# Hybrid decoder layer on eight cores: rotary tables built in the pooling stage, two expert loads issued behind the routing

## What was changed

The tables of all 2048 positions are built by the same operations in the pooling stage, five steps behind each tile, into two buffers of 2048 columns. The sine is taken at the end of that stage, by one operation on ScalarE for each table. The rotation stage has no table work, and reads slices of the two buffers. The loads of experts 2 and 3 are issued behind the barrier that ends the routing, ahead of the expert loop, in place of the last steps of the stage of the output projection; experts 0 and 1 stay where they were.

```diff
@@ pooling stage @@
+        cs_all = cv(R3, 0, 2048)
+        sn_all = cv(R3, 2048, 2048)
+        t_posi = cv(R1, 2048, 512, I32)
...
+        tab_thunks = []
+        for tb_ in range(4):
+            tbs_ = slice(tb_ * 512, (tb_ + 1) * 512)
+            tab_thunks.append(lambda tbs_=tbs_: P.dma("sp", lambda e: e.dma_start(out=t_posi, in_=pos[:, tbs_].partition_broadcast(128)), writes=["posi"]))
+            tab_thunks.append(lambda: P.op("dve", lambda e: e.tensor_copy(out=t_posf, in_=t_posi), reads=["posi"], writes=["posf"]))
+            for dst_, key_, off_ in ((sn_all, "sn_all", 0.0), (cs_all, "cs_all", 0.25)):
+                d_ = dst_[:, tbs_]
+                tab_thunks.append(lambda off_=off_: P.op("dve", lambda e: e.tensor_scalar(out=t_rr, in0=t_posf, scalar1=invf[:, 0:1], scalar2=off_, op0=ALU.mult, op1=ALU.add),
+                                                         reads=["posf", "invf"], writes=["rr"]))
...
+                tab_thunks.append(lambda d_=d_, key_=key_: P.op("dve", lambda e: e.tensor_tensor(out=d_, in0=t_rr, in1=t_nf, op=ALU.add), reads=["rr", "nf"], writes=[key_]))
@@ for tile in range(NT), behind the pooling matmuls @@
+            for _ in range(5):
+                if tab_thunks:
+                    tab_thunks.pop(0)()
@@ behind the tiles, ahead of the barrier @@
+        while tab_thunks:
+            tab_thunks.pop(0)()
+        P.op("act", lambda e: e.activation(out=sn_all, in_=sn_all, func=AF.Sin, scale=TWO_PI), reads=["sn_all"], writes=["sn_all"])
+        P.op("act", lambda e: e.activation(out=cs_all, in_=cs_all, func=AF.Sin, scale=TWO_PI), reads=["cs_all"], writes=["cs_all"])
@@ rotation stage @@
-        def table_thunks(tb):
...
-            P.op("dve", lambda e: e.tensor_tensor(out=rt1[cb], in0=pb(ba), in1=csb[tp_], op=ALU.mult),
-                 reads=["pb%d" % ba, "cs%d" % tp_, "qb%d" % cb], writes=["rt1%d" % cb])
-            P.op("dve", lambda e: e.tensor_tensor(out=rt2[cb], in0=pb(bb), in1=snb[tp_], op=ALU.mult),
-                 reads=["pb%d" % bb, "sn%d" % tp_], writes=["rt2%d" % cb])
+            P.op("dve", lambda e: e.tensor_tensor(out=rt1[cb], in0=pb(ba), in1=cs_all[:, tbs], op=ALU.mult),
+                 reads=["pb%d" % ba, "qb%d" % cb], writes=["rt1%d" % cb])
+            P.op("dve", lambda e: e.tensor_tensor(out=rt2[cb], in0=pb(bb), in1=sn_all[:, tbs], op=ALU.mult),
+                 reads=["pb%d" % bb], writes=["rt2%d" % cb])
...
-        for f_ in table_thunks(0):
-            f_()
-        pend_tab = []
         for u in range(len(units) + 1):
             if u < len(units):
                 tb, which, h = units[u]
-                if which == 0 and h == 0:
-                    if tb + 1 < 4:
-                        pend_tab = table_thunks(tb + 1)
-                    if tb < 2:
-                        ada_chunk(10 + tb)
+                if which == 0 and h == 0 and tb < 2:
+                    ada_chunk(10 + tb)
                 u_s0(u)
             if u >= 1:
                 u_s1(u - 1)
-            for _ in range(3):
-                if pend_tab:
-                    pend_tab.pop(0)()
@@ stage of the output projection @@
-            if NT <= step < NT + 2 * EG:
+            if NT <= step < NT + EG:
                 load_expert(step - NT, step - NT, extra=["catT", "woutg", "woutgA", "woutgB"])
@@ ahead of the expert loop @@
         NG = NE // EG
+        for i in range(EG):
+            load_expert(EG + i, EG + i)
```

More of the change, by code:

```diff
@@ L409, in build_nc @@
         load_win(4, wslot[1], "ws1")
+        cs_all = cv(R3, 0, 2048)
+        sn_all = cv(R3, 2048, 2048)
+        t_posi = cv(R1, 2048, 512, I32)
+        t_posf = cv(R1, 2560, 512)
+        t_rr = cv(R1, 3072, 512)
+        t_nf = cv(R1, 3584, 512)
+        t_ni = t_posi
+        tab_thunks = []
[7 more added lines that the diff above has]
+                                                         reads=["posf", "invf"], writes=["rr"]))
+                tab_thunks.append(lambda: P.op("dve", lambda e: e.tensor_copy(out=t_ni, in_=t_rr), reads=["rr", "posf"], writes=["posi"]))
+                tab_thunks.append(lambda: P.op("dve", lambda e: e.tensor_copy(out=t_nf, in_=t_ni), reads=["posi"], writes=["nf"]))
+                tab_thunks.append(lambda: P.op("dve", lambda e: e.tensor_tensor(out=t_rr, in0=t_rr, in1=t_nf, op=ALU.subtract), reads=["rr", "nf"], writes=["rr"]))
+                tab_thunks.append(lambda: P.op("dve", lambda e: e.tensor_single_scalar(out=t_nf, in_=t_rr, scalar=0.5, op=ALU.is_gt), reads=["rr"], writes=["nf"]))
+                tab_thunks.append(lambda: P.op("dve", lambda e: e.tensor_tensor(out=t_rr, in0=t_rr, in1=t_nf, op=ALU.subtract), reads=["rr", "nf"], writes=["rr"]))
+                tab_thunks.append(lambda: P.op("dve", lambda e: e.tensor_single_scalar(out=t_nf, in_=t_rr, scalar=-0.5, op=ALU.is_lt), reads=["rr"], writes=["nf"]))
+                tab_thunks.append(lambda d_=d_, key_=key_: P.op("dve", lambda e: e.tensor_tensor(out=d_, in0=t_rr, in1=t_nf, op=ALU.add), reads=["rr", "nf"], writes=[key_]))
         p_tok = [cv(R3, TB + 4096 + i * 512, 512) for i in range(2)]
@@ L464, in build_nc @@
         load_win(1, wslot[1], "ws1")
[L465 to L472, removed]
+        qdec = cv(R3, 14080, 512, F32, "p (h c) -> p h c", h=4)
         qb = [cv(R3, TB + 4096 + i * 256, 256, BF16) for i in range(2)]
```

## The computation

```python
def reference(x, c, positions, ...):           # x (8, 2048, 1024); one sequence for each core
    ang = positions[..., None] * inv_freq      # (8, 2048, 64)
    cos, sin = jnp.cos(ang), jnp.sin(ang)
    shift1, scale1, gate1, shift2, scale2, gate2 = split(silu(c) @ w_ada + b_ada, 6)
    u = layer_norm(x) * (1 + scale1) + shift1
    q, k, v, g, p = split(u @ w_in, 5)         # 512 columns each; 4 heads of 128
    qr, kr = rotary(q, cos, sin), rotary(k, cos, sin) * 128 ** -0.5
    r = group_norm(retention(qr, kr, v)) * ret_gn_w        # chunks of 128
    pool_out = (multi_scale_pool(p) @ w_pool) * pool_scale
    mix = concat([silu(g) * r, pool_out]) @ w_out
    x = layer_norm(ALPHA * x + gate1 * mix, ln1_w, ln1_b)
    u2 = layer_norm(x) * (1 + scale2) + shift2
    y = hier_moe(u2, ...)                      # 32 gated-MLP experts (1024 -> 256 -> 1024), top-1 group, top-2 inside it
    return layer_norm(ALPHA * x + gate2 * y, ln2_w, ln2_b)
```

## The kernel as it stood

| what | value |
| --- | --- |
| time, median of 2 runs | 2427.08 us (2421.19 to 2432.97) |
| the profiled execution's own time | 2413.33 us |
| its span, the slowest of 8 cores | 2411.8 us (cores 2376.6 to 2411.8) |
| TensorE matmul busy | 1913.1 us (79%) |
| VectorE busy | 953.2 us (40%) |
| GpSimd busy | 767.8 us (32%) |
| ScalarE busy | 477.8 us (20%) |
| share of the chain that ended last | PE 53%, DMA 16%, DVE 13%, issue 7%, POOL 7% |

### Its profile

The page is one execution under the profiler, slowest core; times in us unless marked ns, Lnnn a source line. Parts: engine busy times, 40 slices in busy tenths (PEclk is TensorE's granted clock), DMA queues, the critical chain, the costliest instruction groups (busy, mean ns, idle before and its releaser), DMA issues.

```text
span 2411.8 us, 27599 instructions; the slowest of 8 cores (2376.6 to 2411.8 us)
## 1 busy us (share of the span) xinstructions
PE 1913.1 (79%) x8596; PEld 843.2 (35%) x8596; DVE 953.2 (40%) x1585; ACT 477.8 (20%) x774; POOL 767.8 (32%) x684
## 2 busy tenths in 40 slices
PE   3258657371775499999999999999999999999863
PEld 1124322241343343434333334334334343343321
DVE  1500077573775233333333333233333323333444
ACT  0322212130354211111111111111111111111121
POOL 1200036065122224323323333243243233233343
PEclk8578889585886599999999999999999999999885
DMA  9542320003113503032131230330330320321011
GB/s 140 144 68 36 53 39 1 10 1 70 53 53 57 83 1 53 1 53 35 18 53 18 36 53 9 44 53 1 53 51 3 53 38 16 53 35 18 18 53 70
DMA packets 105367, 102.37 MB, mean 42 GB/s; under 512 B 5116, under 2 KB 88316, under 8 KB 105224
## 3 DMA queue, kind: packets, MB, share of 16 engines
q0 software_dynamic: 94512, 70.39, 20.7%
q1 hardware_dynamic: 10712, 30.22, 4.0%
HBM read 162.60 MB, written 8.39 MB: 71 GB/s over the span
## 4 chain that ended last, share of the span: by engine, by line
PE 53%; DMA 16%; DVE 13%; issue 7%; POOL 7%; ACT 2%; DVEq 1%; SPq 0%; POOLq 0%; ACTq 0%
PE pb L952 29%; PE pb L919 14%; DMA R<-w 11%; DVE RC L300 3%; POOL R L958 2%; DMA R<-x 2%; PE pb L420 1%; PE pb L511 1%; PE pb L942 1%; DVE R L924 1%; PE pb L425 1%; DMA R<-w_ada 1%; DVE R L753 1%; DMA R<-w_out 1%; PE pb L340 1%
## 5 line engine op out<-in xcount | busy, mean ns | idle before, releaser
L952 PE MATMUL pb<-R 128*128 128x512 bf16 x4096 | 911.3, 381 | 4.6 <-ACT R L955 4.6
L919 PE MATMUL pb<-R 128*128 128x512 bf16 x2048 | 520.7, 400 | 101.0 <-DVE R L924 88.7
L952 PEld LDWEIGHTS pb<-R 128*128 128x128 bf16 x4096 | 391.5, 98 | 491.3 <-issue 41.1
L958 POOL TENSOR_TENSOR R<-R 128x512 bf16<-128x512 bf16 x256 | 295.5, 1154 | 731.0 <-DVE R L956 724.5
L956 DVE TENSOR_TENSOR R<-pb,R 128x512 bf16<-128x512 f32 x256 | 176.9, 692 | 798.1 <-PE pb L952 663.8
L924 DVE TENSOR_TENSOR R<-R,pb 128x512 f32<-128x512 f32 x512 | 352.1, 688 | 149.1 <-PE pb L919 143.6
L919 PEld LDWEIGHTS pb<-R 128*128 128x128 bf16 x2048 | 184.3, 101 | 425.8 <-issue 285.3
L955 ACT ACTIVATE R<-pb 128x512 f32<-128x512 f32 x256 | 152.6, 597 | 515.4 <-PE pb L952 515.4
L944 ACT ACTIVATE R<-pb 128x512 bf16<-128x512 f32 x128 | 76.4, 597 | 699.4 <-PE pb L942 699.4
L898 POOL TENSOR_TENSOR R<-R 128x2048 bf16<-128x2048 bf16 x32 | 130.3, 4093 | 25.7 <-issue 25.7
L809 POOL DMA_DIRECT2D R<-w x32 | 28.0, 876 | 254.7 <-DMA R<-w 230.1
(11 more groups left out here) (139 smaller groups left out, 1417.0 us busy)
## 6 DMA issues: line engine op xcount, KB each, us to landing
R<-w POOLq DMA_DIRECT2D x96, 512.0 KB, 7.5
R<-x SPq DMA_DIRECT2D x32, 512.0 KB, 3.7
R<-w_ada POOLq DMA_DIRECT2D x12, 1024.0 KB, 11.4
out<-R SPq DMA_DIRECT2D x16, 512.0 KB, 2.6
R<-w_in POOLq DMA_DIRECT2D x5, 1024.0 KB, 16.9
R<-w_out POOLq DMA_DIRECT2D x1, 2048.0 KB, 24.2
R<-pos SPq DMA_DIRECT2D x4, 256.0 KB, 6.1
R<-amat SPq DMA_DIRECT2D x1, 768.0 KB, 5.5
```

Source lines behind the costliest of these rows:

```text
L919: P.op("pe", lambda e, par=par, ei=ei, fc=fc, ti=ti, slot=slot, hh=hh, by=by, idx=idx: e.matmul(pb(by), lhsT=hT[par][:, ei, fc, ti * 128:( ...
L952: P.op("pe", lambda e, a=a, kc=kc, fs=fs, slot=slot, tbs=tbs, bh=bh: e.matmul(pb(bh), lhsT=w13[slot][:, a, kc, fs], rhs=u2T[:, kc, tbs], s ...
L958: P.op("pool", lambda e, hb=hb, par=par, ei=ei, fc=fc, gi=gi: e.tensor_tensor(out=hT[par][:, ei, fc, :], in0=t_t[hb], in1=gsb[gi], op=ALU. ...
```

## Forecast, written ahead of the run

VectorE was taken to hold up TensorE in the rotation; 34 us from the tables plus 2 us net from the loads made 36 us off 2427, 2391 us. Range 2374 to 2407 us; within 2% 0.83, slower 0.02.

## Timing with the edit

Change in run time: -1.5%.

| | before | after |
| --- | --- | --- |
| time, median of 10 and 11 runs | 2422.18 us | 2385.23 us |
| ratio of after to before | | 0.9845, 95% interval 0.9811 to 0.9879 |
| span of the slowest core, profiled execution | 2411.8 us (core 3) | 2386.3 us (core 7) |
| VectorE busy on that core | 953.2 us | 935.4 us |

The change makes the kernel 37 us faster. First the busy time by stretch, in the columns of the earlier trace rows: the pooling stage, the main part of the rotation, and the first experts.

A forecast was written before the change was run, and what follows sets the result against it.

The forecast's parts named there:

- The rate of the rotation: Rotation stage: a block of eight units takes about 19 us without table work; four blocks plus some 10 us.
- The start: Head of the rotation: adaLN addition stood behind two table chains on VectorE; rotation starts at about 306, first projection was 314.34.
- Little cost in the pooling stage: Pooling stage: some 40 us of VectorE table work can run ahead there; two long sines may cost 2 us.
- the way named as the strongest to a slower kernel: Pooling stage: table work delays the adaLN chunks by its whole 40 us; time about 2431 us.
- The loads: Two experts' loads moved: routing about 7 us sooner, TensorE perhaps loses 5 us in first experts; net gain 2 us.
- the loss in the first experts: Behind the barrier: GpSimd waits about 20 us, first gating multiply about 12 us later, TensorE loses perhaps 5 us.
- The tables: Table work moved from rotation to pooling stage: rotation ends near 393 instead of about 427, a gain of 34 us.

## Afterwards

### Why the prediction was right

**The cause of the gain.** The kernel is 37 us faster (ratio 0.9845, interval 0.9811 to 0.9879) because the building of the rotary tables left the stage in which TensorE waited for VectorE. In the profiled executions the rotation shrank from 112.1 to 82.4 us and began 10.1 us sooner, counted from the first v matmul, against 2.4 us that the pooling stage began later: 37.4 us. With the tables alone moved, those two stretches were the same to 0.2 us (152.8 and 82.4 us).

**The rate of the rotation: mechanism right, size a little low.** The forecast was that without table work a block of eight units takes 19 us, by the last block of the kernel before, where no table is left to build. It put the stage at 86 us (four blocks and 10 us of slow start, adaLN chunk and tail); it took 82.4 us. A middle block took 18.5 us (28.7 before), and the rest of the stage 8.4 us. The wait that went is TensorE's for VectorE's first rotation multiply. The waits of before and then of after, in us in total, times, and the longest (L511 and L509 are the projection's matmul before and after, L523 and L521 the first rotation multiply; L528 is GpSimd's multiply by the decay in the kernel after):

```profile
PE pb L511 <- DVE R L523: 32.7, 20, 3.1
```

```profile
DVE R L521 <- POOL R L528: 19.4, 16, 1.4
...
PE pb L509 <- DVE R L521: 9.1, 17, 0.7
```

TensorE's wait fell from 32.7 to 9.1 us. Of the 29.7 us that the stage lost, 23.0 are TensorE's idle time (35.0 to 12.0 us, medians of the eight cores) and 6.6 lie in the matmuls themselves (76.9 to 70.3 us busy). The granted clock was 0.92 in the main part of the stage before, where TensorE stood again and again, and 1.00 after. The forecast names no clock, but it took its rate from a stretch that ran at 0.98, so what the clock gave is contained in that rate. By the waits, what bounds the q units now is GpSimd: VectorE waits 16 times for GpSimd's multiply by the decay, and two operations of about 1.27 us on GpSimd follow each other in every q unit, about 2.6 us a unit.

**The start: right.** The forecast took the late start for VectorE's order of work: the small adaLN addition stood behind two table chains, and the weights were there before 314 us (in the trace they landed at 305.0 us). It said 8 us sooner. Counted from the first v matmul it was 10.1 us, and 7.7 us net of the later start of the pooling stage; what the first projection waits for now is its weights. With only the first block of tables put back at the head of the stage 8.8 of the 10.1 us were lost again, while the rate stayed.

**Little cost in the pooling stage: nearly right.** The forecast was that some 40 us of table work would run ahead there, with 2 us for two long sines at the end. The table work took 35.9 us of VectorE (55.6 us in the rotation stage before) and delayed no adaLN chunk, so that the way named as the strongest to a slower kernel (the chunks late by 40 us) did not come about. The two long sines took 1.90 us each, and the gap from the stage's last eviction to the next stage's first matmul grew from 2.9 to 5.0 us (medians of the eight cores), the 2 us of the forecast. What was missed: the first v matmul comes 2.4 us later in all four kernels that build tables in this stage (29.4 to 30.5 us behind the last transposition, against 27.4). The loads of positions run there beside the projection weights. The weights of v took 13.4 to 14.4 us from issue to landing in these four kernels and 11.6 us in the two others (medians of the eight cores), and in the rotation stage it is the other way round: the weights of q took 9.7 to 9.8 us in the three kernels without position loads there and 11.9 to 12.2 us in the three with them. With the first block of tables put back both stages have such loads, and both transfers take the longer time. No run moved the position loads alone.

**The loads: a sum near nil as forecast, from two wrong terms.** The forecast was 7 us gained ahead of the routing and 5 us lost in the first experts, net 2 us. Measured: 8.4 us gained ahead of the routing, 2.2 us more on the way to the experts, which the forecast lacked, and 11.0 us lost, net about nil. The term that failed is the loss in the first experts. The forecast had GpSimd wait some 20 us for the loads, its first gating multiply come 12 us later, and TensorE lose 5 us. The waits were right: 5.51 and 14.36 us, 19.9 us in all. But the six issues, which the forecast does not name, took another 6.6 us, and with the scaling of w2 behind them GpSimd reached its first gating multiply 25.4 us after the first expert matmul (8.6 us before), 16.8 us later. TensorE, two buffers ahead, stood 8.79 us, and its first ten matmuls behind the stop ran at the lower of the clock's two levels (1.2 of 2.4 GHz). Busy time by stretch, after, core 7, in us (x instructions): TensorE matmul, TensorE weight load, VectorE, ScalarE, GpSimd, then the granted clock, DMA share and GB/s:

```profile
813.15:817.30 4.15, 4.15 (x10) 1.43 (x11) 1.16 (x2) 1.09 (x2) 2.59 (x3) 0.50 0.00 0
817.50:820.50 3.00, 3.00 (x15) 1.20 (x13) 0.02 (x1) 0.60 (x1) 1.15 (x1) 1.00 0.00 0
```

At the rate of the second row the ten would have taken about 2 us, so some 2 us of the 11.0 are the clock's (an estimate from these two rows). When GpSimd no longer had to wait between the transfers, the distance from the first expert matmul to the first addition of an expert's output went from 43.2 back to 32.2 us, and the kernel was at 0.9774 (0.9718 to 0.9829) of the one before. So the deferral as made gives and takes back about the same; the loads are not what made the kernel faster. With the loads alone moved the ratio was 0.9975 (0.9945 to 1.0006).

The second wait, for w1 of expert 3, was longer than those of the kernel before (7.65 to 9.33 us), where w1 went out behind w3 and w2 of another expert too. The w3 ahead of it landed 12.8 us after its issue began, where those of the kernel before took 6.0 to 7.1 us; what is new beside it are the two broadcasts of the layer norm's weights. The issue of that w3 took 2.44 us beside a copy on VectorE, but this is not the reason: on core 5 it took 1.20 us, and the wait was 13.87 us all the same. That the broadcasts are the cause was not tried.

**Why the total was so close.** 2391 us was forecast from 2427 us, a gain of 36 us, and 37 us came. The tables gave 3 us more than forecast, and the loads 2 us less: two misses of opposite sign, so that the last microseconds of the agreement are luck.

### What to carry to other kernels

Put elementwise work that depends on nothing in the stage where its engine is idle; to price it, look for a stretch of the same loop in which that work has already run out, and use its rate. In an in-order queue a small operation on the critical path inherits everything issued ahead of it, so the head of a stage is worth a look of its own. A load that is deferred costs its issuer's waits where it lands: give the parts of one buffer separate keys (11.0 us here), or issue from an engine that has nothing behind the load (not tried here).

### What the runs showed of the hardware

Some of the table operations took longer in the rotation stage than in the pooling stage. The same 68 operations (17 for each 512 positions) took 55.6 us of VectorE before and 35.9 us after. The three groups that grew most, two subtractions (L494, L496) and a cast (L493), by form (busy us, mean ns, then idle before), before the change in the rotation stage:

```profile
L494 DVE TENSOR_TENSOR R<-R 128x512 f32<-128x512 f32 x8 | 10.8, 1354 | 0.8
L496 DVE TENSOR_TENSOR R<-R 128x512 f32<-128x512 f32 x8 | 10.4, 1304 | 1.2 <-DVE R L495 0.5
L493 DVE CAST R<-R 128x512 f32<-128x512 int32 x8 | 8.7, 1084 | 0.8
```

and the same three after, in the pooling stage:

```profile
L428 DVE TENSOR_TENSOR R<-R 128x512 f32<-128x512 f32 x8 | 5.5, 692 | 0.8
L430 DVE TENSOR_TENSOR R<-R 128x512 f32<-128x512 f32 x8 | 5.5, 692 | 0.8
...
L427 DVE CAST R<-R 128x512 f32<-128x512 int32 x8 | 3.4, 427 | 0.7
```

These three kinds took 29.9 us beside GpSimd's rotation adds and 14.4 us where GpSimd does hardly anything. In the kernel before, too, the first chain, ahead of GpSimd's first add, had them at 0.69 and 0.43 us. Whether an operation grew went by when it began. Timeline of before, core 3:

```profile
321.51 0.42 DVE L492 CAST R<-R 128x512 int32<-128x512 f32 x1
321.75 1.30 POOL L528 TENSOR_TENSOR R<-R 128x512 f32<-128x512 f32 x1 [27.01 <-DVE R L525]
322.03 1.30 DVE L493 CAST R<-R 128x512 f32<-128x512 int32 x1
...
323.26 1.26 POOL L530 TENSOR_TENSOR R<-R 128x512 bf16<-128x512 f32 x1 [0.20 <-POOL R L528]
323.44 1.62 DVE L494 TENSOR_TENSOR R<-R 128x512 f32<-128x512 f32 x1
```

The cast L492 began ahead of GpSimd's add and took its 0.42 us; L493 and L494 began inside a GpSimd operation and ended 0.3 to 0.5 us after it. The last addition of a chain (L498), with two on-chip inputs like the subtractions, always began ahead of GpSimd's add and kept its 0.68 us. The Trainium skill, page "SBUF — State Buffer", section "Who interferes with whom", says that a VectorE operation with two SBUF inputs contends with a GpSimd operation that reads SBUF, that a VectorE operation in a two-port mode contends with GpSimd too, and that the one issued first has the shared ports for its whole instruction. The trace agrees: the operations that began second are the long ones, while the rotation multiplies, with one input in the accumulators, keep their 0.68 to 0.69 us in both kernels. In which mode the cast runs no run shows. So 19.7 of the 55.6 us that the table work cost in the rotation stage were the company it kept; how much of the 29.7 us of the stage that is was not tried.

The second thing is how much the wait for one transfer of the same size varies with what is under way: behind the barrier, w1 of expert 2, with no other expert's load in flight, held GpSimd's next transfer 5.51 us; w1 of expert 3, issued behind two transfers and beside two broadcasts, 14.36 us. In the kernel before, w1 behind two transfers and without the broadcasts held it 7.65 to 9.33 us.
